# Two history columns moved from the middle to the end of a core's own columns

### Which function is being tuned?

```python
h = rmsnorm(x, norm_g)
proj = h @ w_in
q, k, v, g_a, f_pre, cb, cc, ch, g_c = jnp.split(proj, SPLIT_POINTS, axis=-1)
...
u = cc * ch
u_pad = jnp.concatenate([conv_past, u], axis=1)      # two rows of history
y = sum(conv_w[i] * u_pad[:, i:i + n] for i in range(CONV_W))
z = cb * y
...
mix = jnp.concatenate([rmsnorm(att, att_g) * jax.nn.silu(g_a),
                       rmsnorm(z, conv_g) * jax.nn.silu(g_c)], axis=-1)
out = x + mix @ w_out
```

### Which lines change?

The two history columns of the new rows move from between the prompt rows and the new rows to the end of the own columns. C and h still take 142 columns. q, B, the gates and the output product take columns 2 to 139, 138 in all, and all tiles behind them are 138 wide. When h is multiplied by C, the columns are put back into the old order, so that the convolution runs over 140 columns as before: one operation becomes three (130, 2 and 10 columns). The product with B becomes two (128 and 10 columns). A memset of two columns of `att_t` falls away.

```diff
@@ -39,9 +39,10 @@
 NB = 2 * PB + 1
 EPS = 1e-6
 HALO = 2
-OC = HALO + P + HALO + QS
-YC = OC - HALO
-S0 = P + HALO
+YC = P + QS
+UC = P + HALO + QS
+OC = HALO + UC
+S0 = P
 KVF = 2 * AD + NH
 
 CHUNKS = [(0, 320), (320, 640), (640, KVF)]
@@ -149,7 +150,7 @@
         conv, _ = region(conv_at, spot[0])
         c_sb = conv("c_sb", [P, OC], F32)
         u_sb = conv("u_sb", [P, OC], F32)
-        y_cv = conv("y_cv", [P, YC], F32)
+        y_cv = conv("y_cv", [P, UC], F32)
         a_sq = region(conv_at, spot[0])[0]("a_sq", [P, CJ, YC], F32)
 
         qp_hi = put("qp_hi", [P, NH, P], F32R)
@@ -361,7 +362,7 @@
 
         def own_cols(kind):
 
-            return slice(0, OC) if kind in "Ch" else slice(HALO, OC)
+            return slice(0, OC) if kind in "Ch" else slice(HALO, HALO + YC)
 
         def score_bank(i):
 
@@ -480,7 +481,7 @@
             sp.wait_ge(vf_taken, NT)
             sp.dma_start(v_own, v_sb[:, OWN, :]).then_inc(v_stored, 16)
             load_block(NOWN + 3)
-            sp.dma_start(y_out[:, :, :], x_own[:, :, HALO:OC]).then_inc(residual_loaded, 16)
+            sp.dma_start(y_out[:, :, :], x_own[:, :, HALO:HALO + YC]).then_inc(residual_loaded, 16)
             sp.wait_ge(u_kept, 2 * CJ)
             sp.dma_start(last_u, u_last[:, :, :]).then_inc(u_stored, 16)
             sp.wait_ge(lf_made, 1)
@@ -845,19 +846,22 @@
                     dve.tensor_copy(c_sb[:, :], got).then_inc(block_taken, 1)
                     dve.wait_ge(block_taken, b + 1)
                 if kind == "h":
-                    dve.tensor_tensor(u_sb[:, :], got, c_sb[:, :], ALU.mult).then_inc(block_taken, 1)
+                    for to, c0, n in ((0, 0, HALO + P), (HALO + P, HALO + YC, HALO), (UC - QS + HALO, HALO + P, QS)):
+                        ins = dve.tensor_tensor(u_sb[:, to:to + n], got[:, c0:c0 + n], c_sb[:, c0:c0 + n], ALU.mult)
+                    ins.then_inc(block_taken, 1)
                     dve.wait_ge(block_taken, b + 1)
 
                     s = slice(HALO + P, HALO + P + HALO)
                     link(dve.tensor_tensor(u_sb[:, s], u_sb[:, s], past[:, j, :], ALU.add))
                     dve.tensor_copy(u_last[:, j, 0:2], u_sb[:, P:P + HALO]).then_inc(u_kept, 1)
                     dve.tensor_copy(u_last[:, j, 2:4], u_sb[:, OC - HALO:OC]).then_inc(u_kept, 1)
-                    link(dve.tensor_scalar(y_cv[:, :], u_sb[:, 0:YC], tap[:, j, 0:1], None, ALU.mult))
+                    link(dve.tensor_scalar(y_cv[:, :], u_sb[:, 0:UC], tap[:, j, 0:1], None, ALU.mult))
                     for n in (1, 2):
-                        link(dve.scalar_tensor_tensor(out=y_cv[:, :], in0=u_sb[:, n:n + YC], scalar=tap[:, j, n:n + 1],
+                        link(dve.scalar_tensor_tensor(out=y_cv[:, :], in0=u_sb[:, n:n + UC], scalar=tap[:, j, n:n + 1],
                                                       in1=y_cv[:, :], op0=ALU.mult, op1=ALU.add))
                 if kind == "B":
-                    dve.tensor_tensor(z[:, j, :], got, y_cv[:, :], ALU.mult).then_inc(block_taken, 1)
+                    dve.tensor_tensor(z[:, j, 0:P], got[:, 0:P], y_cv[:, 0:P], ALU.mult)
+                    dve.tensor_tensor(z[:, j, S0:YC], got[:, S0:YC], y_cv[:, UC - QS:UC], ALU.mult).then_inc(block_taken, 1)
                     dve.wait_ge(block_taken, b + 1)
 
             def own_norm(k0, k1):
@@ -1064,9 +1068,6 @@
             for i in range(2, NH):
                 scale_p(i - 1)
                 top(i)
-                if i == 2:
-
-                    dve.memset(att_t[:, :, P:S0], 0.0)
                 if i == 3:
 
                     dve.wait_ge(o_turned, 1)
@@ -1499,11 +1500,11 @@
         q0 = min(c * QS, NS - QS)
         own_x = np.zeros((OC, DM), np.float32)
         own_x[HALO:HALO + P] = x[c * P:(c + 1) * P]
-        own_x[HALO + S0:] = xs[q0:q0 + QS]
+        own_x[HALO + P:HALO + YC] = xs[q0:q0 + QS]
         state = np.zeros_like(a["state_conv"][0, 0])
         if c:
             own_x[0:HALO] = x[c * P - HALO:c * P]
-            own_x[HALO + P:HALO + S0] = xs[q0 - HALO:q0]
+            own_x[HALO + YC:] = xs[q0 - HALO:q0]
         else:
             state = a["state_conv"][0, 0]
         seen = np.array([c == last_core] + [b <= c for b in order] + [True] * (NB - PB))
```

### What did one profiled run look like?

How to read it: one execution, slowest core, us unless ns; L and a number is a source line. 1 busy time by engine, 2 the same in 40 slices (tenths; PEclk the granted TensorE clock), 3 DMA queues, 4 the chain that set the end, 5 groups by cost and what they waited for, 6 DMA issues and landing times.

```text
span 218.6 us, 3679 instructions; the slowest of 8 cores (215.0 to 218.6 us)
## 1 busy us (share of the span) xinstructions
PE 208.2 (95%) x1469; PEld 198.3 (91%) x1469; DVE 115.9 (53%) x267; ACT 89.2 (41%) x168; POOL 13.7 (6%) x28
## 2 busy tenths in 40 slices
PE   8299999999999999999999999999998999999992
PEld 8299999999999999999999999999766788889992
DVE  0284874826346125895308501468577896766241
ACT  2375646637244404332472424812374453333300
POOL 3002400000000000000000020030000000001041
PEclk9959999999999999999999999999999999999999
DMA  5989794899993563535353218938995000200002
GB/s 96 257 289 293 234 306 151 273 316 317 322 363 100 195 192 96 172 118 180 84 206 93 70 44 208 324 141 258 304 292 221 1 3 0 96 3 0 0 24 84
DMA packets 12721, 36.76 MB, mean 168 GB/s; under 512 B 1696, under 2 KB 3872, under 8 KB 12576
## 3 DMA queue, kind: packets, MB, share of 16 engines
q1 hardware_dynamic: 12704, 36.52, 53.0%
HBM read 35.14 MB, written 1.37 MB: 167 GB/s over the span
## 4 chain that ended last, share of the span: by engine, by line
PE 91%; DMA 4%; DVE 2%; ACT 1%; SPq 0%; issue 0%; POOLq 0%
PE ps L1161 21%; PE ps L1120 14%; PE ps L1121 14%; PE ps L1122 14%; PE ps L1366 7%; PE ps L1351 6%; DMA xr<-in_x_tiles 4%; PE ps L1315 3%; PE ps L1299 2%; PE ps L1301 2%; PE ps L1300 2%; PE ps L1151 2%; PE ps L1249 1%; PE ps L1264 1%; DVE pt_s L1059 1%; PE ps L1333 0%
## 5 line engine op out<-in xcount | busy, mean ns | idle before, releaser
L1120 PE MATMUL ps<-w_hi,xh 128*128 128x320 f32 (+1 forms) x192 | 64.6, 337 | 4.2 <-DVE xh L786 4.1
L1121 PE MATMUL ps<-w_lo,xh 128*128 128x320 f32 (+1 forms) x192 | 62.6, 326 | 0.0
L1122 PE MATMUL ps<-w_hi,xh 128*128 128x320 f32 (+1 forms) x192 | 62.3, 325 | 0.0
L1120 PEld LDWEIGHTS ps<-w_hi,xh 128*128 128x128 f32 x192 | 37.0, 193 | 4.8 <-DVE w_lo L791 4.8
L1122 PEld LDWEIGHTS ps<-w_hi,xh 128*128 128x128 f32 x192 | 37.1, 193 | 0.0
L1121 PEld LDWEIGHTS ps<-w_lo,xh 128*128 128x128 f32 x192 | 37.1, 193 | 0.0
L1161 PE MATMUL ps<-ho,ring 128*128 128x140 f32 (+1 forms) x240 | 30.7, 282 | 0.0
L1161 PEld LDWEIGHTS ps<-ho,ring 128*128 128x128 f32 x240 | 30.0, 189 | 0.0
L791 DVE SCALAR_TENSOR_TENSOR w_lo<-w_raw,small_f,w_hi 128x1032 fp32r<-128x1032 f32 (+2 forms) x9 | 11.0, 1222 | 15.2 <-ACT w_hi L518 15.2
L1161 PE MATMUL ps<-ho,w_raw 128*128 128x140 f32 (+1 forms) x144 | 18.6, 282 | 0.0
L1161 PEld LDWEIGHTS ps<-ho,w_raw 128*128 128x128 f32 x144 | 18.1, 189 | 0.0
(11 more groups left out here) (182 smaller groups left out, 261.9 us busy)
## 6 DMA issues: line engine op xcount, KB each, us to landing
ring<-in_w_blocks SPq DMA_DIRECT2D x20, 512.0 KB, 7.3
w_raw<-in_w_blocks SPq DMA_DIRECT2D x12, 512.0 KB, 6.2
w_raw<-in_w_kvf SPq DMA_DIRECT2D x8, 516.0 KB, 6.9
xt<-in_x_rows SPq DMA_DIRECT2D x8, 512.0 KB, 6.4
xr<-in_x_tiles SPq DMA_DIRECT2D x6, 512.0 KB, 6.2
ckt<-in_cached_kt SPq DMA_DIRECT2D x2, 1024.0 KB, 10.3
cv<-in_cached_v SPq DMA_DIRECT2D x1, 2048.0 KB, 11.6
xr<-in_x_tiles SPq DMA_DIRECT2D x2, 384.0 KB, 9.3
```

What stands on the lines that cost most here:

```text
L1120: pe.matmul(out, a_hi, b_hi_, start=first, stop=False)
L1121: pe.matmul(out, a_hi, b_lo_, start=False, stop=False)
L1122: return pe.matmul(out, a_lo, b_hi_, start=False, stop=last)
```

### How fast was the old version?

| | before |
|---|---|
| device time, median of 3 | 220.59 us |
| profiled execution: its time | 220.4 us |
| profiled execution: span of the slowest core | 218.6 us |
| TensorE (PE) busy | 208.2 us, 95% |
| weight loads (PEld) busy | 198.3 us, 91% |
| VectorE (DVE) busy | 115.9 us, 53% |
| ScalarE (ACT) busy | 89.2 us, 41% |
| GpSimd (POOL) busy | 13.7 us, 6% |
| mean granted clock of TensorE over the 8 cores | 0.983 to 0.992 |

### What was expected?

TensorE, 91% of the chain, was taken to bound the kernel where the change acts; 384 instructions times 1.8 ns save 0.68 us, with VectorE's added 2.0 us hidden in idle time: 219.95 us, between 219.6 and 220.5.

### Faster or slower?

Change in run time: -0.55%.

The changed kernel takes 219.32 us, median of 7 runs (218.69 to 220.23); the kernel before, beside it, 220.63 us (220.35 to 221.13, 7 runs). The ratio is 0.9945, with a 95% interval from 0.9928 to 0.9962: faster by 1.2 us by this ratio, 0.8 to 1.6 us. The profiled execution took 219.81 us, its slowest core 218.0 us. In the first set of experiments the cores of one die or of both ran at a granted clock of 0.85 to 0.87, so of those four kernels no times are compared, and what is read of them is the span (first to last instruction) and the stretch of the cores at 0.97 or more alone.

The account below looks back on a forecast made before the run.

Parts of the forecast that it names:

- the sum: Whole kernel: 0.68 us less on TensorE, nearly all on the chain, added VectorE operations hidden; 219.95 us forecast.
- The column price: Own blocks and output product on TensorE: 0.89 ns a column, 1.8 ns for two, 384 instructions, 0.68 us.
- The added VectorE operations: Copies for h and B: about 0.5 us per convolution block, 2.0 us in all, expected to fill VectorE's idle time.
- way to a slower end: Stages with h and B: VectorE lacks slack, late releases stall TensorE, 2.0 us on chain; 221.9 us; slower chance 0.07.
- the loads and stores as they were: Loads and stores of the whole kernel: they keep their number and nearly their size.

Follow-up runs that it names:

- the first set of experiments: Four kernels: new column order at 140 columns; changed kernel at old addresses; changed kernel again; ten more columns off. Stretches 177.88, 177.26, 177.21 and 175.07 us; no times compared.

### Why was the prediction right on the columns and too small in the sum?

The change made the kernel faster by 1.2 us (ratio 0.9945, 0.9928 to 0.9962), and by 1.45 us when it was timed again (0.9934, 0.9909 to 0.9959). The forecast was 0.65 us, with the lower end of the range, 219.6 us, above the 219.32 us measured.

**The column price held.** The prediction put two columns at 1.8 ns in each of 384 TensorE instructions, 0.68 us. From the first own product to VectorE's last scaling of the output, a core that meets no further wait takes 177.9 us before and 177.25 after: 0.65 us, and the same on such cores of every other trace with these widths. With the new order of columns and the old width that stretch took 177.88 to 177.89 us, so it is the width and nothing else. This is the main cause that is shown: about half of what was measured. That the sum came so close is partly luck. Its price was read between transposes of 128 columns (109 ns) and output products of 140 (119 ns), and output products of 128, run later, took 111 to 112 ns: the two columns were worth 0.03 us in sixteen instructions of the own blocks, as it said, but 0.02 in sixteen of the output product.

**The added VectorE operations are free, as it said.** They were priced at 2.0 us in all (in the trace, 1.8), set into time in which VectorE waits for TensorE. The kernel with eleven of the twelve and no other change took 0.9998 of before (0.9983 to 1.0012). The prediction's way to a slower end, these operations on the chain at 221.9 us, falls.

**The step that failed is the sum**: that the gain on TensorE's chain is the gain in time, with the loads and stores as they were. In its place the runs showed more: from 37 executions of the kernel before to 13 of the changed one the span fell by 1.0 us in the mean of all cores (216.79 to 215.77) and by 1.5 us on the slowest (218.66 to 217.14). It goes with the width, and not with the order, the added operations or the addresses: in one set of runs, on the cores at a granted clock of 0.97 or more, the mean span was 216.88 us for the kernel before, 216.83 with the new order, the added operations and 140 columns, and 215.51 with 138 columns and the old addresses.

What the width does beside the 0.65 us is shown in part. The time is that of the slowest of eight cores, and a core ends with its last store, which the store queue waits for 1.3 to 1.9 us or, on some cores, 2.4 and more. With 140 columns the long one stands on 8 of 32 traced cores, and on each of the eight a load of instructions of about 16 KB began 0 to 0.6 us ahead of the store; some of the store's packets then come over 1 us late. No core with the short one has a load there. With 138 columns the long one stands on 2 of 40 cores, without that load; with the output at 128 columns on 1 of 8, with it. On the two a shorter piece of another instruction queue starts 1.9 us ahead, 1.1 and 1.2 us long, but such a piece, 0.3 to 1.1 us long, stands about there on the other 38 cores as well, so what made these two long isn't shown. A long last store on a core that started late makes that core the slowest, so its price counts more in the time than in the mean.

How much this gives was worked out from the traces, as an estimate: for each of eight cores a start was drawn from the 80 traced ones, then 177.9 or 177.25 us added, and an end drawn from the traced cores of that width (24 and 32, of the kernels without the idle waits and with all columns). The slowest core comes at 218.4 us with 140 columns and 217.3 with 138, 1.1 us apart; 0.65 of that are the columns, so about 0.4 us the ends. Further waits inside the stretch are left out of it. The executions themselves gave:

| kernel | executions | mean of all cores, us | mean of the slowest core, us |
|---|---|---|---|
| before, two sets | 16 and 21 | 216.71 and 216.85 | 218.56 and 218.74 |
| before, added VectorE operations | 10 | 216.73 | 218.53 |
| before, 64 idle waits on TensorE | 8 | 216.58 | 218.05 |
| changed, two sets | 7 and 6 | 215.94 and 215.56 | 217.40 and 216.83 |
| changed, 64 idle waits on TensorE | 12 | 215.73 | 217.54 |

With 64 idle waits on TensorE's queue, meant to shift its instruction loads, and all 140 columns the kernel took 0.9969 of before (0.9945 to 0.9993), and the long last store stood on 1 core of 8. That speaks for the last store as a cause of the rest.

**What stays open.** How much of the rest the last store accounts for isn't settled. The changed kernel with the same waits took 0.9969 as well (0.9953 to 0.9986), where the changed kernel without them took 0.9934 and 0.9945; the intervals touch, and no run shows whether the waits cost it something. In its trace the slowest core lost 1.9 us to further waits inside the stretch, 1.1 of it for VectorE and 0.4 for a weight load. Part of what its slowest core gains does not reach the time: the time is 2.2 us above the slowest core's span there, 2.0 in the changed kernel and 1.8 before. And why the load falls ahead of the last store with 140 columns and not with 138 isn't shown; the number of VectorE instructions is not the reason (3 of 8 cores with the added operations alone), and moving the tiles back to the old addresses brought no long end on eight cores.

### What carries over to other kernels?

Where TensorE's queue is full, the price of a column can be read from two widths of one trace; read it between instructions of the same kind, since here transposes and products of 128 columns differ by 2.5 ns. But the time of eight cores is that of the slowest: read, beside the chain, how the cores differ in their starts and ends, since a change that makes a late end rarer can move the time by more than the chain shows. Before you narrow a product further, measure the price at the width you go to: here the own blocks gave 0.9 ns a column from 142 to 138 and 0.6 from 138 to 128.

### What did the runs show of the hardware that was not expected?

A load of instructions can hold up a store. On 9 of the 80 traced cores one packet of the instruction queue, 0.9 to 1.7 us long, started 0 to 0.6 us ahead of the last store; on all nine 5 to 8 of the store's 128 data packets started over 1 us late, and the store queue waited 2.4 to 3.4 us instead of 1.3 to 1.9. The page before shows 12 packets and 0.20 MB in that queue, about 16 KB each. The Trainium skill, page "Runtime: NRT & Kernel Launch", section "Instruction fetch mechanics", says that each sequencer loads instructions in blocks of 16 KiB through a DMA queue of its own, and that crossing a block is mostly hidden. The size agrees with this trace. What the block costs a store beside it that section does not say; here it was 1.1 us and more on such a core.

Float32 products with 128 weights by 142, 140 and 138 columns follow one another at 121, 119 and 117.5 ns an instruction (1.94, 1.91 and 1.88 us in sixteen), and at 128 columns at 111 ns, 2.5 ns above the 109 ns of the transposes of 128 columns beside them (0.87 us in eight). What holds the own products above that isn't shown.
